# Where the weights of a hybrid decoder layer are rounded to bf16, and the order of one slot

## The edit

- The last 512 rows of w_out no longer pass through landing slots. Two DMAs on GpSimd's queue (one for each half of the columns, 1 MB of float32 each) write them as bf16 straight into the weight tile. They are issued after the scaling of tile 4. Four pieces of w_out are left, not eight; GpSimd rounds its halves in slot 0 where the first four stood, VectorE its halves in slot 1, after the masking of the retention scores.
- ScalarE rounds the first halves of the attention gate's weights, ahead of its last copy before slot 0; VectorE did so in slot 0.
- In slot 0 VectorE sums the squares of q and k and scales them for tile 4 ahead of the rounding of the state and the normalising of tile 0, and ScalarE takes the norms of q and k ahead of the statistics of tile 6 and of the group norm.

The diff, cut to its core:

```diff
@@ -37,7 +37,8 @@
 W_FRONT = [(0, c0, 512, c, 2) for c0 in (C_QK, C_V, C_SQ) for c in (0, 2, 4, 6)]
 W_FRONT += [(0, C_SKV, 256, c, 4) for c in (0, 4)]
 W_GATES = [(0, c0, 512, c, 2) for c0 in (C_RG, C_SG) for c in (0, 2, 4, 6)]
-W_OUT = [(1, c0, 512, c, 2) for c0 in (0, 512) for c in (0, 2, 4, 6)]
+
+W_OUT = [(1, c0, 512, c, 2) for c0 in (0, 512) for c in (0, 2)]
 PIECES = W_FRONT + W_GATES + W_OUT
 N_FRONT = len(W_FRONT)
 LATE_SLOTS = (0, 1, 2, 3, 5, 6)
@@ -53,9 +54,14 @@
     return sum(piece_slot(m) == piece_slot(n) for m in range(n + 1))
 
 
-def casts_done(n):
-
-    return sum(p[4] // 2 for p in PIECES[:n + 1])
+def first_half_by(n):
+
+    return "act" if PIECES[n][:2] == (0, C_SG) else "dve"
+
+
+def casts_done(n, engine):
+
+    return sum(p[4] // 2 for m, p in enumerate(PIECES[:n + 1]) if engine in ("pool", first_half_by(m)))
 
 
 def pieces_of(matrix, c0):
@@ -241,6 +247,7 @@
         dxr = [sem(f"x_again{i}") for i in range(NXR)]
         drt = [sem(f"rope_in{i}") for i in range(4)]
         dw = [sem(f"weights_in{i}") for i in range(10)]
+        dwo = [sem(f"wout_swa_in{i}") for i in range(2)]
 
         d_xT = [sem(f"xT_in{i}") for i in range(2)]
         d_qkT = [sem(f"qkT_in{i}") for i in range(2)]
@@ -252,9 +259,9 @@
         (p_e, p_x, p_qk, p_v, p_sq, p_skv, p_tqk, p_rg, p_sg, p_tqn, p_s, p_ps, p_kv, p_pr, p_pv, p_o) = sems(
             "pe_bias pe_xT pe_qk pe_v pe_sq pe_skv pe_qkT pe_rg pe_sg pe_qnT pe_s pe_ps pe_kv pe_pr pe_pv pe_o")
         (a_sum, a_ln, a_rs, a_vb, a_sqq, a_sqk, a_vx, a_lnq, a_rq, a_qkT, a_gr, a_gs, a_qnT, a_p, a_lng, a_gn,
-         a_e, a_es) = sems(
+         a_e, a_es, a_cast) = sems(
             "act_sum act_ln act_rs act_vb act_sqq act_sqk act_vext act_lnq act_rq act_qkT act_gr act_gs act_qnT "
-            "act_P act_lng act_gn act_E act_esink")
+            "act_P act_lng act_gn act_E act_esink act_cast")
         (v_set, v_ident, v_oh, v_rb, v_rbm, v_xT, v_rot, v_redq, v_redk, v_qn, v_kn, v_sT, v_T, v_Tb, v_bn, v_ag, v_y, v_den,
          v_rec, v_ms, v_ot, v_qkw, v_mt, v_kwq, v_ebc, v_ebp, v_cast) = sems(
             "dve_set dve_ident dve_oh dve_rb dve_rbm dve_xT dve_rot dve_redq dve_redk dve_qn dve_kn dve_sT dve_T dve_Tb dve_bn "
@@ -262,6 +269,8 @@
         g_set, g_xn, g_qkr, g_p, g_mr, g_gs, g_cast = sems(
             "pool_set pool_xn pool_qkr pool_P pool_mr pool_gs pool_cast")
 
+        cast_sem = {"act": a_cast, "dve": v_cast, "pool": g_cast}
+
         def rot_view(table):
             return table.rearrange("p (h d) -> p h d", h=8).unsqueeze(2).to_broadcast([128, 8, 2, 32])
 
@@ -287,6 +296,12 @@
             else:
                 engine.wait_ge(d_qnT[t % 2], 16 * ((t - LEAD) // 2 + 1))
 
+        def wait_cast(engine, n, k):
+
+            half = PIECES[n][4] // 2
+            by = first_half_by(n) if k < half else "pool"
+            engine.wait_ge(cast_sem[by], casts_done(n, by) - half + k % half + 1)
+
         def cast_operands(n, k):
 
             matrix, c0, cols, first, _ = PIECES[n]
@@ -305,8 +320,8 @@
 
                 if t < NXR:
                     last = max(n for n in range(len(PIECES)) if piece_slot(n) == 4 + t)
-                    sp.wait_ge(v_cast, casts_done(last))
-                    sp.wait_ge(g_cast, casts_done(last))
+                    wait_cast(sp, last, PIECES[last][4] // 2 - 1)
+                    wait_cast(sp, last, PIECES[last][4] - 1)
                 else:
                     sp.wait_ge(d_out[2 * (t % NXR)], 16 * (t // NXR))
                     sp.wait_ge(d_out[2 * (t % NXR) + 1], 16 * (t // NXR))
@@ -322,8 +337,8 @@
                     _, _, cols, first, chunks = PIECES[n]
                     before = [m for m in range(n) if piece_slot(m) == piece_slot(n)]
                     if before:
-                        sp.wait_ge(v_cast, casts_done(before[-1]))
-                        sp.wait_ge(g_cast, casts_done(before[-1]))
+                        wait_cast(sp, before[-1], PIECES[before[-1]][4] // 2 - 1)
+                        wait_cast(sp, before[-1], PIECES[before[-1]][4] - 1)
                     src = (wout_d if matrix else win_d).rearrange("(c p) n -> p c n", p=128)
                     sp.dma_start(out=wslot[piece_slot(n)][:, :].rearrange("p (c n) -> p c n", c=chunks),
                                  in_=src[:, first:first + chunks, c0:c0 + cols]).then_inc(dw[piece_slot(n)], 16)
@@ -434,12 +449,7 @@
                 for c in range(8):
                     if t == 0:
                         last = [m for m in pieces_of(0, c0) if PIECES[m][3] <= c][-1]
-                        half = PIECES[last][4] // 2
-                        k = c - PIECES[last][3]
-                        if k < half:
-                            pe.wait_ge(v_cast, casts_done(last) - half + k + 1)
-                        if k >= half:
-                            pe.wait_ge(g_cast, casts_done(last) - half + k - half + 1)
+                        wait_cast(pe, last, c - PIECES[last][3])
                     ins = pe.matmul(out[:, 0:n], xT[t % NXT][:, c, :], w_in_bf[:, c, c0:c0 + n],
                                     start=c == 0, stop=c == 7)
                 ins.then_inc(done, 1)
@@ -630,12 +640,11 @@
                 if first and t + 1 == NT:
                     pe.wait_ge(v_sT, 2 * NT)
                 for c in chunks:
-                    if t == 0:
+                    if t == 0 and c < 4:
                         last = [m for m in pieces_of(1, hf * 512) if PIECES[m][3] <= c][-1]
-                        if c % 2 == 0:
-                            pe.wait_ge(v_cast, casts_done(last))
-                        if c % 2 == 1:
-                            pe.wait_ge(g_cast, casts_done(last))
+                        wait_cast(pe, last, c - PIECES[last][3])
+                    if t == 0 and c == 4:
+                        pe.wait_ge(dwo[hf], 16)
                     if c == 0:
                         pe.wait_ge(d_mTr, 16 * (t + 1))
                     if c == 4:
@@ -714,6 +723,13 @@
             out_part(NT - 1, 1, LOWER)
 
         def act_program(act):
+            def cast(n):
+
+                act.wait_ge(dw[piece_slot(n)], 16 * slot_turn(n))
+                for k in range(PIECES[n][4] // 2):
+                    out, landed, scale = cast_operands(n, k)
+                    act.activation(out, landed, AF.Copy, scale=scale).then_inc(a_cast, 1)
+
             def norm_stat(t):
                 act.wait_ge(dx[t % NXS], 16 * (t // NXS + 1))
                 if 1 < t < LEAD + 3:
@@ -844,6 +860,8 @@
                 if f > 0:
                     copy_qnT(f - 1)
             norm_stat(5)
+            for n in pieces_of(0, C_SG):
+                cast(n)
             copy_qnT(3)
             for t in range(NT):
                 f = t + LEAD
@@ -852,19 +870,22 @@
                     copy_v(f)
                 if t > 0:
                     exps(t, 1)
-                if f + 2 < NT:
+                if t > 0 and f + 2 < NT:
                     norm_stat(f + 2)
                 if f < NT:
                     square_q(f)
                     square_k(f)
                     copy_sv(f)
+                if t == 0:
+                    qk_norm(f)
+                    norm_stat(f + 2)
                 if t >= TAIL:
                     gate_ret(t)
                     gate_swa(t)
 
                     act.activation(warm[:, :], eps5[:, :], AF.Exp)
                 gn_norm(t)
-                if f < NT:
+                if 0 < t < TAIL:
                     qk_norm(f)
                 if t < TAIL:
                     gate_ret(t)
@@ -1044,7 +1065,7 @@
             dve.wait_ge(v_mt, 6)
             dve.tensor_scalar(mtmp[:, 4:5], mtmp[:, 4:5], -1.0, None, ALU.mult, ALU.bypass).then_inc(v_mt, 1)
             qk, v_, sq, skv = pieces_of(0, C_QK), pieces_of(0, C_V), pieces_of(0, C_SQ), pieces_of(0, C_SKV)
-            rg, sg = pieces_of(0, C_RG), pieces_of(0, C_SG)
+            rg = pieces_of(0, C_RG)
             copy_xT(0)
             cast(qk[0])
             copy_xT(1)
@@ -1093,31 +1114,29 @@
                 f = t + LEAD
                 if f < NT:
                     rotate(f)
-                if t == 0:
-                    cast(sg[0])
-                    cast(sg[1])
                 mask_ret(t)
-                if t == 0:
-                    cast(sg[2])
-                    cast(sg[3])
+                if t == 1:
+                    for n in pieces_of(1, 0) + pieces_of(1, 512):
+                        cast(n)
+                if t == 0:
+                    sum_q(f)
                 if t + 1 < NT:
                     update_state(t)
+                if t == 0:
+                    sum_k(f)
                 stats(t)
+                if t == 0:
+                    scale_qk(f)
                 if t + 1 < NT:
                     state_bf(t)
-                if f < NT:
+                if 0 < t < TAIL:
                     sum_q(f)
                     sum_k(f)
                 if t < TAIL:
                     normalize(t)
```

(34 more changed lines are left out.)

## What the kernel has to compute

```python
def reference(x, norm_w, w_in, ret_norm_w, q_norm_w, k_norm_w, sinks, rel_bias, w_out):
    h = rms_norm(x, norm_w)                                  # x: (8, 2048, 1024), float32
    proj = jnp.einsum('bsd,de->bse', h, w_in)                # w_in: 1024 x 2816
    rq, rk, rv, rg, sq, sk, sv, sg = jnp.split(proj, offsets, axis=-1)
    rq, rk = rotary(rq), rotary(rk)                          # 4 heads of 64
    ro = retention(rq, rk, rv)                               # chunks of 128, running state per head
    ro = group_norm(ro) * ret_norm_w * jax.nn.silu(rg)       # 512 channels
    so = sliding_window_attention(sq, sk, sv, q_norm_w, k_norm_w, sinks, rel_bias)
    so = so * jax.nn.silu(sg)                                # 512 channels
    mixed = jnp.concatenate([ro, so], axis=-1)
    return x + jnp.einsum('bse,ed->bsd', mixed, w_out)       # w_out: 1024 x 1024
```

## Baseline

| what | value |
|---|---|
| time, median of 3 executions | 327.11 us (326.58 to 327.91) |
| profiled execution, its own time | 325.35 us |
| span in the profile (slowest core) | 322.7 us |
| spans of the eight cores | 320.1 to 322.7 us |
| PE busy | 273.8 us (85%) |
| DVE / POOL / ACT busy | 200.0 / 184.7 / 172.1 us (62 / 57 / 53%) |
| chain that ended last, by engine | PE 51%, DVE 21%, issue 11%, DMA 7%, ACT 4%, POOL 3% |
| DMA | 56.60 MB, mean 175 GB/s |

### Profiler output for the unedited kernel

How to read it: one execution, slowest core, us unless ns; L and a number is a source line. 1 busy time by engine, 2 the same in 40 slices (tenths; PEclk the granted TensorE clock), 3 DMA queues, 4 the chain that set the end, 5 groups by cost and what they waited for, 6 DMA issues and landing times.

```text
span 322.7 us, 7068 instructions; the slowest of 8 cores (320.1 to 322.7 us)
## 1 busy us (share of the span) xinstructions
PE 273.8 (85%) x1726; PEld 132.2 (41%) x1726; DVE 200.0 (62%) x589; ACT 172.1 (53%) x334; POOL 184.7 (57%) x202
## 2 busy tenths in 40 slices
PE   1574899577849999999999999999999997979763
PEld 1422355323215454545453535354545443424231
DVE  1443584659545676768585858594949485665461
ACT  3430054554516567666666666666655669546330
POOL 2437291448576475756666575757574747773730
PEclk9995599979587999999999999999999999989799
DMA  7999919759999884859494756576654535334313
GB/s 181 297 317 328 292 52 253 214 155 274 300 282 231 183 199 123 224 118 206 130 213 121 210 130 203 138 209 116 170 89 114 150 54 152 99 115 116 98 48 116
DMA packets 64102, 56.60 MB, mean 175 GB/s; under 512 B 45408, under 2 KB 46528, under 8 KB 64064
## 3 DMA queue, kind: packets, MB, share of 16 engines
q1 hardware_dynamic: 64064, 56.16, 65.4%
HBM read 37.14 MB, written 8.39 MB: 141 GB/s over the span
## 4 chain that ended last, share of the span: by engine, by line
PE 51%; DVE 21%; issue 11%; DMA 7%; ACT 4%; POOL 3%; DVEq 1%; SPq 1%; POOLq 1%; ACTq 0%
PE p_b L443 40%; DVE s_ys L975 4%; PE p_b L643 4%; DMA s_st<-w_out 3%; DMA s_st<-w_in 3%; DVE s_bst L964 3%; DVE s_xr L1005 2%; PE p_b L525 2%; DVE s_par L946 2%; DVE s_ssq L907 2%; DVE s_qkn L917 2%; PE p_b L577 1%; PE p_b L563 1%; DVE s_bmv L967 1%; DVE s_ssq L900 1%
## 5 line engine op out<-in xcount | busy, mean ns | idle before, releaser
L443 PE MATMUL p_b<-s_w_in_bf,s_xT 128*128 128x512 bf16 (+1 forms) x768 | 180.6, 385 | 19.2 <-DVE s_qkn L917 6.2
L443 PEld LDWEIGHTS p_b<-s_w_in_bf,s_xT 128*128 128x128 bf16 x768 | 73.2, 102 | 99.0 <-issue 45.5
L643 PE MATMUL p_b<-s_w_out_bf,s_mT 128*128 128x512 bf16 x256 | 58.0, 379 | 3.6 <-DMA s_mT<-s_mixed 3.6
L1169 POOL TENSOR_TENSOR s_Pbf<-s_Pff,s_EBc 128x512 bf16<-128x512 f32 x32 | 39.9, 1266 | 20.8 <-ACT s_Pff L810 20.8
L1178 POOL TENSOR_TENSOR s_mixed<-s_ys,s_gates 128x512 bf16<-128x512 f32 x16 | 20.3, 1268 | 46.5 <-ACT s_gates L790 44.4
L810 ACT ACTIVATE s_Pff<-p_b,s_mtmp 128x512 f32<-128x512 f32 x54 | 35.4, 687 | 17.1 <-POOL s_Pbf L1169 16.7
L643 PEld LDWEIGHTS p_b<-s_w_out_bf,s_mT 128*128 128x128 bf16 x256 | 24.6, 98 | 34.0 <-issue 5.2
L932 DVE TENSOR_TENSOR s_sT<-p_b,s_par 128x256 bf16<-128x256 f32 x32 | 12.1, 419 | 34.5 <-PE p_b L563 34.5
L1147 POOL TENSOR_SCALAR s_xn<-s_xs,s_ss 128x1024 bf16<-128x1024 f32 x16 | 18.9, 1184 | 20.4 <-ACT s_ss L731 14.9
L1185 POOL TENSOR_TENSOR s_ys<-s_gates,s_den 128x256 f32<-128x256 f32 x32 | 19.0, 612 | 17.1 <-DVE s_den L990 16.8
L810 ACT ACT_TABLE_LOAD x12 | 15.4, 1283 | 24.1 <-PE p_b L525 24.1
(11 more groups left out here) (97 smaller groups left out, 352.9 us busy)
## 6 DMA issues: line engine op xcount, KB each, us to landing
s_xs<-x SPq DMA_DIRECT2D x16, 512.0 KB, 4.2
s_xr<-x SPq DMA_DIRECT2D x16, 512.0 KB, 5.4
out<-s_xr SPq DMA_DIRECT2D x32, 256.0 KB, 2.3
s_st<-w_in SPq DMA_DIRECT2D x14, 512.0 KB, 9.7
s_rt<-rope SPq DMA_DIRECT2D x16, 256.0 KB, 4.5
s_st<-w_out SPq DMA_DIRECT2D x6, 512.0 KB, 9.4
s_xr<-w_in SPq DMA_DIRECT2D x5, 512.0 KB, 15.9
s_xr<-w_out SPq DMA_DIRECT2D x2, 512.0 KB, 9.7
```

What stands on the lines that cost most here:

```text
L443: ins = pe.matmul(out[:, 0:n], xT[t % NXT][:, c, :], w_in_bf[:, c, c0:c0 + n], start=c == 0, stop=c == 7)
L643: ins = pe.matmul(b_out(t)[hf][:, :], mT[t % 2][:, c, :], w_out_bf[:, c, hf * 512:(hf + 1) * 512], start=first and c == chunks[0], stop=la ...
L1169: pool.tensor_tensor(Pbf[2 * g + which][:, :], p_buffer(t, which, g), EB[:, g * 4:(g + 1) * 4, :].rearrange("p h i -> p (h i)"), ALU.mult) ...
```

## Forecast, written ahead of the run

From about 110 us TensorE was taken to set the time, so slot 0's gains should reach the end. The terms 4 + 2.5 + 1.5 - 2 = 6 us gave 321 us, with a range of 316.5 to 326.

## On the chip

The kernel now needs 1.3% more time.

The changed kernel takes 331.56 us (median of three executions, 330.94 to 331.91), beside 327.4 us for the kernel before on the same chip: a ratio of 1.0127, 95% interval 1.0093 to 1.016. It is slower by 1.3%, where I had forecast 321 us. A fourth execution, in which one die ran at a lower granted clock (361.82 us), is left out of the comparison; the median of all four is 331.74 us. The profiled execution took 330.94 us, with spans of 322.4 to 329.4 us over the cores.

What follows compares the result with a forecast made beforehand.

Steps and rivals of the forecast that it cites:

- The wait for the scaled q and k of tile 4: TensorE's projection at 82.19 us waited 3.79 us; earlier sums and scaling and fewer VectorE casts bring it forward some 2.5 us.
- The wait for the rotation of tile 5: TensorE's projection at 95.50 us waited 4.56 us, the rotation standing behind VectorE's last w_out cast; almost all goes, credited 4 us.
- the sum: Total forecast gain: 4 us rotation, 2.5 us scaling, 1.5 us shorter holes, less 2 us for transfers, giving 6 us.
- Shorter holes: Matmuls behind TensorE's two holes took 3.57 us against 1.89 us elsewhere; a better granted clock may return 1 to 2 us.
- the first hole: TensorE's wait of 3.79 us at 82.19 us for the scaled q and k of tile 4.
- GpSimd's two transfers would cost 2 us: Between 58 and 70 us they meet the gate weights; late pieces hold ScalarE's casts ahead of tile 0's exponentials, charged 2 us.
- The strongest way to the other side: Slow GpSimd transfers bring gate pieces 8 us or more late; ScalarE and GpSimd stand ahead of slot 0; about 330 us.

## Afterwards

### Why the prediction was wrong

The main cause of the measured outcome is a load on SyncE's queue that the change made wait. The load of x for the residual of tile 1 goes into a buffer in which a piece of w_out lands first, and it must wait until both engines have rounded that piece. The change moved VectorE's part from slot 0 to slot 1; the load stayed in slot 0, ahead of that slot's transposes on the same in-order queue. SyncE stood there for 21.3 us in the profiled execution (19.5 to 21.7 us over the cores), issued nothing meanwhile, and TensorE waited 5.87 us (mean of the cores) for the transposes of tile 0's mixed channels ahead of its first output projection. With these loads issued behind the transposes, and nothing else changed, the ratio to the kernel before went from 1.0127 (1.0093 to 1.016) to 0.9949 (0.992 to 0.9978, on a second chip): the order is worth 0.0178, or 5.8 us of 325.4 us, and turns a small gain into a loss. With VectorE's casts put back into slot 0 instead, the same wait is gone and the ratio is 0.9975 (0.9945 to 1.0005).

Point by point:

- *The wait for the scaled q and k of tile 4 would shorten by 2.5 us.* Right: 4.09 us before, 1.42 us after (means over the cores), so 2.7 us.
- *The wait for the rotation of tile 5 would go almost whole, worth 4 us.* The wait went: 5.42 us before, none after. The step failed in what it left out. It said that the rotation needs only the projection and the mixing of slot 0, and asked neither what that mixing waits for nor who else waits for the casts that were moved away. Mixing waits for GpSimd, which stands in slot 0 at four pieces of w_out ahead of it, in both kernels; its last two casts there come at 84.9 and 86.0 us in the mean of the cores (82.2 and 84.1 us before), and TensorE waits 3.54 us there (0.69 us before). That these two pieces land later fits the new order on SyncE, which issues them 1.7 us later, behind two other loads; no run tried them in the old order. And the moved casts free the buffers of two loads on SyncE. I had reckoned with VectorE and TensorE alone, never with SyncE's program, though the diff changes waits in it; the sum lacks the 5.87 us, which is why its sign was wrong.
- *Shorter holes would return 1 to 2 us of clock.* At the first hole yes: the eight matmuls behind it took 1.89 us in place of 3.57 us. But the output projection behind the new hole took 1.86 us for 4 matmuls and 4.80 us for the other 12, at a granted clock of 0.80 from 96 to 110 us; the 16 took 3.62 us where no hole stood ahead of them. TensorE's busy time is 273.8 us before and 274.4 us after (271.3 and 271.0 us in the mean of the cores), so the clock returned nothing. With SyncE's loads moved, the mean is 269.0 us: about 2 us came back only where the new hole was closed.
- *GpSimd's two transfers would cost 2 us, by late gate pieces.* The local mechanism was right and its size was 2.7 us: TensorE's wait for the exponentials of tile 0 went from 0.19 to 2.86 us, and it was 1.01 us with the transfers left out. As a cost of the kernel it is none: with the transfers left out, and a constant in place of those weights, the ratio was 1.0184 (1.0126 to 1.0242). The wait moved into that for the mixed channels, which grew to 6.36 us, since the pieces that GpSimd stands at land hardly earlier without the transfers (0.6 us for the last, in the mean of the cores).
- *The strongest way to the other side was slow transfers on GpSimd, ending near 330 us.* The time came out there, but for another reason: without those transfers it was no better (1.0184), and with SyncE's loads moved and the transfers in place it was 0.9949.

The waits add up to the sign: 4.09 + 5.42 + 0.19 + 0.69 = 10.4 us before, 1.42 + 2.86 + 3.54 + 5.87 = 13.7 us after. That is 3.3 us more; the kernel became 4.2 us slower (331.56 less 327.4 us).

Without the wait on SyncE the change still does not bring the 6 us that I had summed, but about 1.7 us (0.0051 of 325.4 us). The waits of 3.30 us for the exponentials and 4.04 us for the mixed channels remain in that kernel. With GpSimd's last two casts moved behind its gating as well, the second of them fell to 1.42 us and the ratio to 0.991 (0.9881 to 0.994); a wait of 2.73 us for VectorE's residual came up in its place. How much of the rest can be had was not tried.

### What to carry to other kernels

When work moves to a later place, list everyone who waits for its result, the buffer that it frees included, and look at where that wait stands in an in-order queue: here a load that nobody needed for another slot held the transposes that everybody needed. Where the DMA share falls while TensorE starves (here 0.31 from 83 to 96 us, and 1.07 with the loads moved), look for what the issuing engine waits for before blaming bandwidth. And count a closed hole as a gain only after finding the wait that ends next at that place.

### What the runs showed of the hardware that I had not expected

A cast on VectorE can take eight times as long while GpSimd works. With the loads and GpSimd's casts moved, VectorE's four casts of w_out in slot 1 (128x512, float32 to bf16, the same form) took, on the core of the profile (duration in ns, min/median/max):

```profile
L904 DVE TENSOR_SCALAR s_w_out_bf<-s_st,s_par x2: 1340/2630/3920, 93.3 to 97.1; 128x512 bf16<-128x512 f32 x2
L904 DVE TENSOR_SCALAR s_w_out_bf<-s_xr,s_par x2: 469/472/476, 98.4 to 98.8; 128x512 bf16<-128x512 f32 x2
```

The timeline of GpSimd in that kernel, over the same stretch:

```profile
93.05 0.73 POOL L1174 TENSOR_TENSOR s_qkr<-s_t 128x256 bf16<-128x256 f32 x1
93.73 0.73 POOL L1175 TENSOR_TENSOR s_qkr<-s_t 128x256 bf16<-128x256 f32 x1
94.41 2.48 POOL L1188 TENSOR_TENSOR s_Pbf<-s_Pff,s_EBp 128x512 bf16<-128x512 f32 x2
96.88 1.31 POOL L1166 TENSOR_SCALAR s_xn<-s_xs,s_ss 128x1024 bf16<-128x1024 f32 x1
```

The two slow casts (3.92 and 1.34 us) lie in the stretch in which GpSimd works without a pause, and the last two (0.47 us each) start from 98.4 us on, when that work has ended (98.19 us). The other traces agree. Over all cores of the eight kernels VectorE makes 1344 casts of this form. The 362 with no GpSimd work beside them took 466 to 484 ns, and each of the 531 that took more than 700 ns overlapped GpSimd's work; other casts overlapped it and were not slowed. Moving two of GpSimd's own casts, with VectorE's program and SyncE's order as in the changed kernel, made the first of the four casts take 3.92 us on six of eight cores, where the changed kernel has 0.87 to 2.58 us.

The Trainium skill, in "SBUF — State Buffer", section "Who interferes with whom", says that VectorE in its two-port modes, open to casts and `tensor_scalar`, contends with GpSimd for a shared pair of ports, and that whichever issues first has the pair for the whole instruction while the other blocks. That a cast is slowed only beside GpSimd's work agrees with it. The 3.92 us are more than one instruction: that cast ended at 97.2 us, after GpSimd's fourth `TENSOR_TENSOR` from the row at 93.05 us on (96.89 us). That the ports are the cause is the Trainium skill's account; no run here shows it.
